# Weight sums of the odd FFN panels: from VectorE over saved buffers to adding DMAs in DRAM, with the signs of the second output half turned

## The diff under test

The `saved` buffers, their loads, the four VectorE sums and the stores are taken out, with the waits of later stages on them. In their place GpSimd, at slots 8 to 50 of the input projection, issues DMAs from `w_up` in DRAM to `sums_scratch` in DRAM, each for one depth block of 128 rows of all nine odd panels (1152 rows of 512 B): eight that copy a first term, sixteen that add to what is there, and two that copy one sum of all panels as the start of the next. Each of the eight steps waits in GpSimd's program for the DMAs of an earlier one. So that every step is an addition, s3 becomes a1 + b1 (it was a1 - b1), and s2, s4, t1, t2, t4 and the products that use them change sign to match; the in-loop sums of the even panels, the token sums and the last combinations (`p7`, `rows_21`, `rows_22`) are rewritten for it.

```diff
--- before.py
+++ after.py
@@ -185,15 +185,7 @@
 SEVEN0 = 4
 SEVENS = KF - SEVEN0
 SAVED = [j for j in range(SEVEN0, KF) if j % 2]
-SAVED_BUFFER = [0, 1, 0, 1, 0, 2, 3, 2, 3]
-SAVED_SLOT = [62, 63, 66, 67, 71, 81, 85, 92, 95]
-SAVED_MOVES = {PANELS.index(("ga", 0)): [("in", 0), ("in", 1)],
-               PANELS.index(("ga", 1)): [("out", 0), ("in", 2), ("out", 1), ("in", 3)],
-               PANELS.index(("ga", 2)): [("out", 2), ("in", 4), ("out", 3)],
-               PANELS.index(("ga", 3)): [("out", 4)],
-               PANELS.index(("gb", 0)): [("in", 5), ("in", 6)],
-               PANELS.index(("gb", 2)): [("out", 5), ("in", 7), ("out", 6), ("in", 8)],
-               BRANCH0: [("out", 7)], BRANCH0 + 1: [("out", 8)]}
+SUM_SLOTS = [8, 14, 20, 26, 32, 38, 44, 50]
 
 
 def plan_aux():
@@ -238,7 +230,7 @@
             j = rounds[n - 1][0]
             assert IDX_TILES[j] not in ATT_TILES or s <= ATT_SLOTS[QH * ATT_TILES.index(IDX_TILES[j])], (s, j)
 
-    for k, s in enumerate(SAVED_SLOT):
+    for k, s in enumerate(SUM_SLOTS):
         put(s, ("sums", k))
     for n, s_ in enumerate(SLOTS):
         if s_.kind == "z":
@@ -270,11 +262,6 @@
 def splits(p):
 
     return p + 1 if p < DOWN0 else p + 1 - SEVENS
-
-
-def saved_turn(k):
-
-    return sum(b % 2 == SAVED_BUFFER[k] % 2 for b in SAVED_BUFFER[:k + 1])
 
 
 def plain_rows_done(i, r, g):
@@ -381,7 +368,6 @@
         dlo = at("dlo", [P, 4, T], F32R, o3)
         silu_in = at("silu_in", [P, 2, T], F32, o3 + 10240)
         y_tok = at("y_tok", [P, TILES, D], F32, o)
-        saved = [at(f"saved{b}", [P, 2048], F32, off) for b, off in enumerate((o1 + 9216, o1 + 17408, o2, o2 + 8192))]
         xn_tok = at("xn_tok", [P, 2, D], F32, o3)
 
 
@@ -460,8 +446,7 @@
         a1_loaded, a2_loaded, b2_loaded = sem("a1_loaded"), sem("a2_loaded"), sem("b2_loaded")
         a1_hi, a2_hi, b2_hi, s13_hi, s24_hi = sem("a1_hi"), sem("a2_hi"), sem("b2_hi"), sem("s13_hi"), sem("s24_hi")
         a1_lo, a2_lo, b2_lo, s13_lo, s24_lo = sem("a1_lo"), sem("a2_lo"), sem("b2_lo"), sem("s13_lo"), sem("s24_lo")
-        saved_in, saved_out = [sem("saved_in0"), sem("saved_in1")], [sem("saved_out0"), sem("saved_out1")]
-        saved_summed = sem("saved_summed")
+        sums_made = sem("sums_made")
         c11_ready, c12_ready, c21_ready, c22_ready = sem("c11_ready"), sem("c12_ready"), sem("c21_ready"), sem("c22_ready")
         x_all_ready, t_made, t_hi, t_lo = sem("x_all_ready"), sem("t_made"), sem("t_hi"), sem("t_lo")
         bsum_ready = sem("bsum_ready")
@@ -608,36 +593,11 @@
                 for d, s in panel_loads(p):
                     sp.dma_start(d, s).then_inc(raw_loaded[p % 2], 16)
 
-            def saved_load(k):
-                b, j = SAVED_BUFFER[k], SAVED[k]
-                if k == 0:
-                    sp.wait_ge(o_ready, len(ATT_TILES))
-                if k == 5:
-                    sp.wait_ge(dlo_ready, 1)
-                    sp.wait_ge(stored, 16 * 8)
-                if saved_turn(k) > 1:
-                    sp.wait_ge(saved_out[b % 2], 16 * (saved_turn(k) - 1))
-                d = saved[b][:, :].rearrange("p (k n) -> p k n", n=P)
-                sp.dma_start(d[:, 0:4, :], b_quads(j, 4)).then_inc(saved_in[b % 2], 16)
-                sp.dma_start(d[:, 4:8, :], b_quads(j, 0)).then_inc(saved_in[b % 2], 16)
-                sp.dma_start(d[:, 8:12, :], a_quads(j, 0)).then_inc(saved_in[b % 2], 16)
-                sp.dma_start(d[:, 12:16, :], a_quads(j, 4)).then_inc(saved_in[b % 2], 16)
-
-            def saved_store(k):
-                b = SAVED_BUFFER[k]
-                sp.wait_ge(saved_summed, 4 * k + 4)
-                sp.dma_start(sums_dram[k], saved[b][:, :]).then_inc(saved_out[b % 2], 16)
-
             load_x(0)
             sp.dma_start(gpre[:, :], A["attn_pre_norm"][0].partition_broadcast(P)).then_inc(gpre_loaded, 16)
             load_x(1)
             for p in range(UP0 + SEVEN0):
                 load(p)
-                for what, k in SAVED_MOVES.get(p, ()):
-                    if what == "in":
-                        saved_load(k)
-                    else:
-                        saved_store(k)
                 if p == 0:
                     for tt in range(2, TILES):
                         load_x(tt)
@@ -664,8 +624,7 @@
 
                 if isinstance(i, int) and i == 2:
                     sp.wait_ge(lo_ready, UP0 + 4)
-                    sp.wait_ge(saved_out[0], 16 * 5)
-                    sp.wait_ge(saved_out[1], 16 * 4)
+                    sp.wait_ge(sums_made, 16 * 26)
                 else:
                     sp.wait_ge(s13_lo, order(i, 0))
                     sp.wait_ge(s24_lo, order(i, 0))
@@ -774,6 +733,51 @@
                     ins = nc.gpsimd.tensor_tensor(wlo[:, p % 2, c], raw[:, p % 2, c], whi[:, p % 2, c].bitcast(F32), ALU.subtract)
                 ins.then_inc(lo_ready, 1)
 
+            def odd_panels(row0, k):
+
+                r = slice((row0[1] + k) * P, (row0[1] + k + 1) * P)
+                c = FFN * row0[0] + SEVEN0 * P
+                return w_up[r, c:c + SEVENS * P].rearrange("p (j two c) -> p j two c", two=2, c=P)[:, :, 1, :]
+
+            a1_w, a2_w, b1_w, b2_w = (0, 0), (0, 4), (1, 0), (1, 4)
+            s1_at, s3_at, s2_at, s4_at = 0, 1, 2, 3
+
+            def sum_of(quad, k=None):
+
+                c = slice(512 * quad, 512 * quad + 512) if k is None else slice(512 * quad + P * k, 512 * quad + P * k + P)
+                return sums_dram[:, :, c].rearrange("j p c -> p j c")
+
+            def first_term(quad, w):
+
+                for k in range(4):
+                    pool.dma_start(sum_of(quad, k), odd_panels(w, k)).then_inc(sums_made, 16)
+
+            def more_terms(quad, w):
+
+                for k in range(4):
+                    pool.dma_start(sum_of(quad, k), odd_panels(w, k), accum_op=ALU.add).then_inc(sums_made, 16)
+
+            def block_sums(n):
+
+                if n >= 2:
+                    pool.wait_ge(sums_made, 16 * {2: 8, 3: 12, 4: 16, 5: 17, 6: 21, 7: 22}[n])
+                if n == 0:
+                    first_term(s1_at, b2_w)
+                elif n == 1:
+                    first_term(s3_at, a1_w)
+                elif n == 2:
+                    more_terms(s1_at, b1_w)
+                elif n == 3:
+                    more_terms(s3_at, b1_w)
+                elif n == 4:
+                    pool.dma_start(sum_of(s2_at), sum_of(s3_at)).then_inc(sums_made, 16)
+                elif n == 5:
+                    more_terms(s2_at, b2_w)
+                elif n == 6:
+                    pool.dma_start(sum_of(s4_at), sum_of(s2_at)).then_inc(sums_made, 16)
+                else:
+                    more_terms(s4_at, a2_w)
+
             staged = 0
             for s, slot in enumerate(SLOTS):
                 if slot.opens and slot.panel + 1 in POOL_SPLITS:
@@ -784,6 +788,8 @@
                     pool.dma_start(dst, stage[:, staged % 2, :]).then_inc(stage_saved[staged % 2], 16)
                     staged += 1
                 for op, n in AUX.get(s, []):
+                    if op == "sums":
+                        block_sums(n)
                     if op == "past":
                         pool.wait_ge(logits_done, NATT)
                         pool.dma_start(state[:, 0, :, :], A["state_gla"][0, 0].rearrange("h d v -> d h v")).then_inc(past_loaded, 16)
@@ -1138,12 +1144,9 @@
                         .then_inc(head_root, 1)
                 elif op == "gsplit":
                     act.wait_ge(head_out, n + 1)
-                    if n == 0:
-                        act.wait_ge(saved_out[0], 16 * 3)
                     nc.scalar.activation(ghi[:, 2 * n:2 * n + 2, :], got[:, 2 * n:2 * n + 2, :], ACT.Copy).then_inc(ghi_ready, 1)
                 elif op == "dsplit":
                     act.wait_ge(stored, 16 * 6)
-                    act.wait_ge(saved_out[1], 16 * 2)
                     nc.scalar.activation(dhi[:, :, :], aqt[:, :, :], ACT.Copy).then_inc(dhi_ready, 1)
 
             for s, slot in enumerate(SLOTS):
@@ -1305,7 +1308,7 @@
                 if not (isinstance(i, int) and i == 2):
                     act.wait_ge(c21_ready, s - 1)
                     act.wait_ge(c22_ready, s - 1)
-                nc.scalar.activation(p7[:, r, :], ps[:, b + 3, 0:HALF], ACT.Copy).then_inc(p7_ready, 1)
+                nc.scalar.activation(p7[:, r, :], ps[:, b + 3, 0:HALF], ACT.Copy, scale=-1.0).then_inc(p7_ready, 1)
 
             def rows_11(i, r):
 
@@ -1679,16 +1682,6 @@
                     dve.wait_ge(ghi_ready, n + 1)
                     nc.vector.tensor_tensor(glo[:, 2 * n:2 * n + 2, :], got[:, 2 * n:2 * n + 2, :],
                                             ghi[:, 2 * n:2 * n + 2, :].bitcast(F32), ALU.subtract).then_inc(glo_ready, 1)
-                elif op == "sums":
-                    b = saved[SAVED_BUFFER[n]]
-                    s1, s3, s2, s4 = (b[:, 512 * i:512 * i + 512] for i in range(4))
```

(25 more changed lines are left out.)

## The program it belongs to

```python
FFN_DIM = 2816
def conv_ffn(xn, conv_prev, w_up, conv_w, conv_b, w_down):
    L = xn.shape[1]
    h = xn @ w_up                                   # w_up: (1024, 2 * 2816)
    hp = jnp.concatenate([conv_prev.astype(h.dtype), h], axis=1)
    hc = conv_b + sum(conv_w[j] * hp[:, j:j + L] for j in range(CONV_W))
    a, b = jnp.split(hc, 2, axis=-1)
    return (jax.nn.gelu(a) * b) @ w_down, hp[:, L:]

def run_layer(x, ...):
    h = rmsnorm(x, attn_pre_norm) @ w_in            # columns for GLA, sparse attention, indexer, gates
    ...                                             # GLA branch, DSA branch
    mixed = (gate_a * (gla_o @ w_branch_gla) + gate_b * (dsa_o @ w_branch_dsa)) @ w_out
    x = x + rmsnorm(mixed, attn_post_norm)
    f, conv_new = conv_ffn(rmsnorm(x, ffn_pre_norm), conv_prev, w_up, conv_w, conv_b, w_down)
    return x + rmsnorm(f, ffn_post_norm), ...
```

## The kernel as it stood

| | before |
|---|---|
| time, median of 3 runs (lowest to highest) | 985.18 us (984.92 to 986.11) |
| profiled execution: own time, span | 986.14 us, 984.4 us |
| busy PE / VectorE / ScalarE / GpSimd | 957.2 / 615.6 / 474.5 / 171.3 us |
| chain of waits: PE / ScalarE / VectorE / issue / DMA / GpSimd | 91% / 3% / 3% / 1% / 1% / 1% |
| DMA queue of SyncE / of GpSimd | 106.49 MB / 22.99 MB |
| HBM read / written | 106.36 MB / 23.11 MB |

### One profiled run, no edit

The page is one execution under the profiler, slowest core; times in us unless marked ns, Lnnn a source line. Parts: engine busy times, 40 slices in busy tenths (PEclk is TensorE's granted clock), DMA queues, the critical chain, the costliest instruction groups (busy, mean ns, idle before and its releaser), DMA issues.

```text
span 984.4 us, 17140 instructions
## 1 busy us (share of the span) xinstructions
PE 957.2 (97%) x6574; PEld 909.9 (92%) x6574; DVE 615.6 (63%) x994; ACT 474.5 (48%) x801; POOL 171.3 (17%) x292
## 2 busy tenths in 40 slices
PE   4989999999999999999999999999999999999997
PEld 4989999999999999999998899999999999788885
DVE  5358777844435448943446587788888889722214
ACT  5354446777422245622124457566666667522112
POOL 3102342222011211101001145211111111200000
PEclk9989999999999999999999999999999999999999
DMA  6721212111276557786436461344444334312323
GB/s 187 164 82 44 87 44 87 43 44 44 74 260 200 196 181 227 255 308 195 154 133 224 132 179 46 100 124 128 119 141 134 117 117 139 125 51 86 134 69 117
DMA packets 121977, 130.27 MB, mean 132 GB/s; under 512 B 14882, under 2 KB 103826, under 8 KB 119616
## 3 DMA queue, kind: packets, MB, share of 16 engines
q1 hardware_dynamic: 115472, 106.49, 34.8%
q0 software_dynamic: 6448, 22.99, 6.6%
HBM read 106.36 MB, written 23.11 MB: 132 GB/s over the span
## 4 chain that ended last, share of the span: by engine, by line
PE 91%; ACT 3%; DVE 3%; issue 1%; DMA 1%; POOL 1%; SPq 0%; ACTq 0%; DVEq 0%; POOLq 0%
PE ps L2025 11%; PE ps L2027 11%; PE ps L2026 11%; PE ps L2034 8%; PE ps L2035 7%; PE ps L2036 7%; PE ps L2350 7%; PE ps L2352 7%; PE ps L2351 7%; PE ps L2191 2%; PE ps L2044 1%; PE ps L2045 1%; PE ps L2325 1%; PE ps L2327 1%; PE ps L2326 1%
## 5 line engine op out<-in xcount | busy, mean ns | idle before, releaser
L2025 PE MATMUL ps<-xs,whi 128*128 128x288 f32 x608 | 184.5, 303 | 0.0
L2026 PE MATMUL ps<-xs,whi 128*128 128x288 f32 x608 | 180.1, 296 | 0.0
L2027 PE MATMUL ps<-xs,wlo 128*128 128x288 f32 x608 | 180.1, 296 | 0.0
L1490 DVE TENSOR_TENSOR wlo<-raw,whi 128x2048 fp32r<-128x2048 f32 (+2 forms) x36 | 79.2, 2201 | 106.8 <-ACT whi L932 106.7
L932 ACT ACTIVATE whi<-raw 128x2048 fp32r<-128x2048 f32 (+2 forms) x47 | 86.1, 1833 | 98.6 <-PE ps L2036 75.3
L2025 PEld LDWEIGHTS ps<-xs,whi 128*128 128x128 f32 x608 | 115.2, 190 | 0.7
L2026 PEld LDWEIGHTS ps<-xs,whi 128*128 128x128 f32 x608 | 115.2, 189 | 0.4
L2027 PEld LDWEIGHTS ps<-xs,wlo 128*128 128x128 f32 x608 | 115.0, 189 | 0.0
L2034 PE MATMUL ps<-whi,xs 128*128 128x256 f32 (+2 forms) x264 | 85.4, 324 | 0.7 <-ACT v_tok L998 0.7
L2035 PE MATMUL ps<-whi,xs 128*128 128x256 f32 (+2 forms) x264 | 83.4, 316 | 0.0
L2036 PE MATMUL ps<-wlo,xs 128*128 128x256 f32 (+2 forms) x264 | 83.3, 315 | 0.0
(11 more groups left out here) (353 smaller groups left out, 2533.6 us busy)
## 6 DMA issues: line engine op xcount, KB each, us to landing
raw<-in_w_in SPq DMA_DIRECT2D x21, 1024.0 KB, 6.3
raw<-in_w_down SPq DMA_DIRECT2D x10, 1024.0 KB, 5.1
saved<-in_w_up SPq DMA_DIRECT2D x36, 256.0 KB, 4.1
sums_scratch<-saved SPq DMA_DIRECT2D x9, 1024.0 KB, 5.8
raw<-sums_scratch SPq DMA_DIRECT2D x9, 1024.0 KB, 4.9
qraw<-in_w_up SPq DMA_DIRECT2D x27, 256.0 KB, 2.9
raw<-in_w_up SPq DMA_DIRECT2D x13, 512.0 KB, 4.1
raw<-in_w_up SPq DMA_DIRECT2D x26, 256.0 KB, 4.5
```

The costliest lines, as they stand in the source:

```text
L1490: nc.vector.tensor_tensor(wlo[:, p % 2, 0:n], raw[:, p % 2, 0:n], whi[:, p % 2, 0:n].bitcast(F32), ALU.subtract).then_inc(lo_ready, 1)
L2025: pe.matmul(out, wh[:, k, c0:c0 + P], xh[:, k, t], start=(k == 0), stop=False)
L2026: pe.matmul(out, wh[:, k, c0:c0 + P], xl[:, k, t], start=False, stop=False)
L2027: ins = pe.matmul(out, wl[:, k, c0:c0 + P], xh[:, k, t], start=False, stop=(k == kn - 1))
```

## On the chip

Slower: a run takes 0.96% more time than it did.

| | before | after |
|---|---|---|
| median (lowest to highest), 6 runs each | 985.34 us (984.92 to 986.11) | 995.44 us (991.73 to 997.42) |
| profiled execution: own time, span | 986.14 us, 984.4 us | 997.09 us, 995.4 us |
| busy PE / VectorE / ScalarE / GpSimd | 957.2 / 615.6 / 474.5 / 171.3 us | 959.9 / 599.7 / 474.6 / 209.6 us |
| HBM read / written | 106.36 / 23.11 MB | 115.79 / 32.55 MB |

The ratio is 1.0096, with a 95% interval of 1.0081 to 1.0111: about 10 us slower. No change had been held likeliest. The profiled execution of the kernel after is the second slowest of its six, 1.65 us above their median, so what its trace shows as lost, 11.0 us in the span, is a little more than the median's 10.1.

What follows compares the result with a forecast made beforehand. TensorE was taken to bound the kernel in both stretches touched. Relief and turned signs at 0 us each, with batches hidden up to about 23 us, summed to 0: 985.0 us, range 983.0 to 998.0, no measurable change likeliest (0.52).

Steps and rivals of the forecast that it cites:

- the sums taken from VectorE are worth nothing: From 280 to 440 us: some 25 us less VectorE work, no TensorE idle time hanging on it, worth 0 us, at most 1.2.
- the turned signs cost nothing: Each replaces one VectorE or ScalarE instruction by another of the same size: 0 us.
- a batch of four DMAs may take up to 23 us without a loss: From 130 to 280 us, between GpSimd's splits: batches estimated at 17 to 30 us, hidden up to about 23, sum then 0.
- nine splits that were said to lie in that stretch: From 130 to 280 us: GpSimd splits nine panels and idles 10 to 17 us before each split.
- The 8 us that a split was allowed to come late: GpSimd splits, 130 to 280 us: estimated that one may come some 8 us late before TensorE needs it.
- The other side: Half-rate adding DMAs, 34 us a batch, delay later splits; TensorE stands about 10 us, giving 995 us; slower had chance 0.38.
- The traffic: The added DMAs lie in a stretch, 130 to 280 us, with a DMA share of only 0.22; no cost was given.

## Review

### Why the prediction was wrong

The change made the kernel 0.96% slower (985.34 to 995.44 us) because its adding DMAs hold GpSimd while they are issued, and GpSimd also makes weight splits (the rest of a weight panel behind its rounded part) that TensorE needs. With the same 26 DMAs and the same signs, but never more than two adding DMAs between two splits, the kernel took 986.6 us, 1.0012 of the kernel before.

- That the sums taken from VectorE are worth nothing, as TensorE is full there: right. In that rearranged kernel, which has all of the relief, nothing was won; in the kernel after the change TensorE is busy for 160.00 of 160 us in that stretch, as before, while VectorE has 23 us less to do.
- That the turned signs cost nothing: right within a microsecond. The up loop starts 10.5 us later and the program ends 11.0 us later.
- That a batch of four DMAs may take up to 23 us without a loss, so that the sum is 0: this step failed. A batch was put at 17 to 30 us, the limit lay within that, and the sum was taken at the good end. The first adding batch took 26.7 us, from its first issue at 131.58 us to the next step, released at 158.28 by its landing. Above all the step took GpSimd as free while a batch is on its way. It is not: three DMAs were issued, and the fourth held the engine for 12.23 us, until those three had landed. So the batch kept it from 131.58 to 150.77 us, 19 us in a gap where it had idled for about 10. (Of the nine splits that were said to lie in that stretch only five do; the idle times of 10 to 17 us were read rightly for those.)
- The 8 us that a split was allowed to come late were an estimate with no row behind it, and too large. The split behind that hold ended 7.8 us late (155.7 for 147.9 us), and TensorE had run out 3.0 us before that, so the slack was about 5 us. After this wait TensorE ran at the lower of its two clock levels (1.2 in place of 2.4 GHz) for some 3 us: its matmuls of 256 columns start 0.21 us apart until 158.7 us and 0.12 us apart from there on, and the granted clock of the slice from 150 to 160 us is 0.83 on average. The lag there came to 4.4 us.
- A term was missing. The next split came 12 us late and ran beside a scan (a running sum) of VectorE, which took 7.21 us in place of 1.36. TensorE waited 4.1 us for the attention work behind it, and the slice from 180 to 190 us shows a clock of 0.83 again. With that one split put behind the scan the kernel took 990.05 us, so the meeting costs nearly half of the loss (0.44 of 0.96%). In the kernel before, with no DMA added but this split moved beside the scan, the scan and its two neighbours took 2.3 us more and the time was 988.13 us for 985.07: a split alone stretches them and costs time, though less than after the change, where they took 6.7 us more. Why it was more there stays open. The issue of adding DMAs beside such a scan, in the kernel with at most two adding DMAs between splits and in the one with the split behind the scan, left it at 1.36 us.

The Trainium skill, page "SBUF — State Buffer", section "Who interferes with whom", says that a VectorE instruction with two inputs in SBUF contends with a GpSimd instruction that reads SBUF, and calls the port pair that they share an exclusive lock. The traces agree as far as they go: the scan, which has two inputs, and the split both slow down (1.36 to 7.21 us, and 5.03 to 7.13 us where the split was moved), and VectorE's MAX8, with one input, does not (0.69 us beside the split at 160.44 us in the kernel before, 0.69 us without one).

- The other side had been priced at 995 us, and 995.44 came out, but in part by another way than the one named, which is luck. It was to be adding DMAs at half the rate, 34 us a batch, that hold up the later splits; the splits did come late, but the batch took 27 us, and nearly half of the loss was the missing term. The price was worth more than the chance of 0.38 that it was given: the batch estimate and its limit overlapped.
- The traffic was rightly left out: from 130 to 180 us, at a DMA share of 0.84, TensorE was busy for 50.00 of 50 us in the kernel with at most two adding DMAs between splits.

### What to carry to other kernels

Here each DMA cost GpSimd, which issued it, 0.98 to 1.70 us, and in every adding batch of four a hold of 8.8 to 12.2 us until the DMAs already issued had landed: whatever stood behind it in the program came late. So before work is moved to the DMAs of an engine, look at what else that engine makes for the bottleneck, and keep the batches small enough for the gaps (here two at a time in place of four, 986.6 in place of 995.44 us). And work that comes late can meet what it never met before: a split that came 12 us late cost 4 to 5 us here, not because TensorE needed it (as late, but behind the scan, it made TensorE wait 0.9 us) but because it ran beside a scan on another engine.

### What the runs showed of the hardware

- An adding DMA of 1152 rows of 512 B, DRAM to DRAM, kept GpSimd for 1.70 us and a plain one for 0.98. From 130 to 180 us the DMA engines were busy for 0.93 of the time at 133 GB/s with the adding DMAs and for 0.62 at 206 GB/s with plain ones in their place:

```profile
130.00:180.00 50.00, 44.58 (x329) 42.34 (x327) 36.17 (x87) 21.55 (x52) 26.25 (x18) 0.97 0.93 133
```

```profile
130.00:180.00 50.00, 50.00 (x389) 48.07 (x388) 39.51 (x111) 27.21 (x68) 20.20 (x19) 1.00 0.62 206
```

- The hold came in front of different DMAs: in the four adding batches after three, two, one and three of them, of 8.8 to 12.2 us, in a batch of plain copies once after two. Each of the four ended some 0.2 to 0.3 us after the last DMA already issued had landed (148.8, 170.5, 208.6 and 256.3 us, for held issues that start at 149.06, 170.70, 208.85 and 256.55 us), and, where several were under way, not after the first of them; the holds of the other kernels end within half a microsecond of that, too. What decides which DMA is held was not tried.
- The profile's HBM read rose by 9.43 MB, which is what the sources alone make: 24 DMAs of 0.59 MB and two copies of 2.36 MB more, nine loads of 1.05 MB less. Reading the targets of the sixteen adding DMAs would be another 9.4 MB; it is not in this count.
